# Sliding-window attention by key group, woven between the query products and the output projection: scores, values, turn within a step

## The chip, the core and the metric

The kernel runs on one core of a Trainium2 chip. The metric is the device time of one launch in microseconds (us), the median over several runs. TensorE is called PE here, VectorE DVE, ScalarE ACT, GpSimd POOL, and SyncE, which issues most DMAs, SP.

## What is computed

A trunk of two layers over 1024 tokens of width 1024 in float32. Layer 0 mixes tokens by pooling, layer 1 by attention; each also has a SwiGLU of width 2816 and a gated embedding. The change is in layer 1's attention, which reads one K/V of 4 key heads; 16 query heads of 64 columns share them in groups of 4:

```python
q = apply_rope((hn @ w_q[j]).reshape(b, s, N_HEADS, HEAD_DIM), cos, sin)
m = sliding_window_sink_attention(q, k_shared, v_shared, sinks[j]) @ w_o[j]
...
scores = jnp.einsum('bnqkgd,bnskd->bnkgqs', qb, kb) * (HEAD_DIM ** -0.5)
valid = (diff >= 0) & (diff < WINDOW) & (kpos >= 0)      # WINDOW = BLOCK = 128
probs = jax.nn.softmax(jnp.concatenate([scores, sink], axis=-1), axis=-1)[..., :-1]
out = jnp.einsum('bnkgqs,bnskd->bnqkgd', probs, vb)      # a block sees itself and the block before
```

## The kernel before

Large products are made in float32 precision by splitting each operand in a high and a low part and adding three products (`product`: hi·hi, lo·hi, hi·lo, each with 512 moving columns). "Cutting" a weight is making these parts: ACT copies the high one (`cut_hi`, `q_cut_hi`), DVE subtracts (`cut_lo`). Engines are synchronised by semaphores only, and every engine runs its instructions in the order in which its block of the program writes them; nothing is scheduled by a planner. So a wait holds all that is written behind it on that engine.

Around the change the order is:

- **Query products** (`q_pe`). 16 products of 24 matmuls, each for 128 query columns (2 heads) and 512 tokens. Product n goes to one of four PSUM banks; ACT copies it to SBUF (`q_copy`), SP swaps the halves of the heads by four small DMAs (`q_swap`), DVE multiplies by cosine and sine and adds (`q_times_cos`, `q_rotated`), which makes the turned query `qo`. Products come by key group, so the four products of group 0 are ready first. Four of the scores are put between the late products.
- **Attention.** 32 steps, one for each pair of token tile (8) and key group (4), tile by tile, with the 4 groups of a tile after one another. A step is: `scores` (PE, 4 matmuls over 64 rows, float32, shown in the trace as 8), `softmax_select`, `softmax_sink`, `softmax_row_max` (DVE), `softmax_exp` (ACT, 4 heads), `softmax_recip` (DVE), `softmax_norm` (POOL), `turn_probs` (PE, 4 transposes), `probs_copy` (ACT), `probs_before` (DVE) and `probs_own` (POOL), `values` (PE), `att_out` (ACT, which writes the result over the query in `qo`). The scores run four steps ahead, in two pairs of banks; turned probabilities and values have two banks each.
- **Output projection** (`o_pe`). 8 tiles of 48 matmuls. The first tile's parts are made by POOL during the attention (`o_first_hi`, `o_first_lo`), and its products run in two pieces: 3 of 8 blocks of rows before the last turn, 5 behind the last values (`o_pe_first`). For the other tiles ACT and DVE make the parts (`o_hi`, `o_lo`). The weight `w_o` is loaded into the slots of a ring, and cut into the place of `x_turned`, which the query products read.
- **Behind it** each tile is normalised, added to the residual `H`, which SP loads back from DRAM (`spill`) as its place held the query weights, and split for the second feed-forward stage.

The PSUM banks before: scores 0 to 3, queries 4 to 7, then turned probabilities 4 and 5, values 6 and 7, output products 2 to 5.

## Time and profile before

| what | value |
|---|---|
| time, median of 3 runs (lowest, highest) | 1946.24 us (1946.12, 1946.34) |
| span of the profiled execution | 1944.6 us |
| what lies around the span, by the median | 1.6 us |
| PE busy, by the page | 97% of the span |
| DVE, ACT, POOL busy | 71%, 46%, 23% |
| PE in the chain that ended last | 88% |

The page gives no time of the profiled execution but its span; the runs differ by 0.2 us, so that the median stands for it. Busy time of PE is from the start to the modelled end of its matmuls, which overlap, so idle time of less than some 0.2 us between matmuls does not show in it; starts are what to count by.

### The profile page before, as it was taken

To read this page: it belongs to the slowest core of one execution; us is meant where nothing else is said; L and a number is where in the kernel's file an instruction comes from. 1 tells how busy PE (TensorE), PEld (TensorE's weight loads), DVE (VectorE), ACT (ScalarE), POOL (GpSimd) and SP (SyncE) were. 2 spreads that over 40 slices of the span, in tenths; PEclk is the share of its full clock that TensorE was granted. 3 is DMA by queue.
4 is the path that set the end of the run, shared out by engine and by line. 5 is a ranking of instruction groups with operands and counts; after the bars stand their busy time and mean duration, and the time that the engine had idled before them with its cause. 6 is when DMAs were issued, how large, how long until landed. Compare 5 with 4: busy or idle time off the path is not lost.

```text
span 1944.6 us, 28061 instructions
## 1 busy us (share of the span) xinstructions
PE 1895.7 (97%) x9006; PEld 1553.0 (80%) x9006; DVE 1380.3 (71%) x2143; ACT 895.7 (46%) x1734; POOL 451.3 (23%) x480
## 2 busy tenths in 40 slices
PE   7799999999999999999999998999999999999998
PEld 7778888888888877888865787888888888888787
DVE  4987777777777787465579458777777777777863
ACT  6744443444444454343268446444444434443631
POOL 2311222222122221110036211221212222222210
PEclk9999999999999999999999999999999999999999
DMA  5333323233332351454330113323333232335201
GB/s 203 109 98 98 96 82 92 80 101 98 97 92 81 93 189 54 136 189 147 92 130 12 49 66 98 102 76 103 97 97 92 81 97 81 97 102 189 88 34 64
DMA packets 228486, 193.74 MB, mean 100 GB/s; under 512 B 13248, under 2 KB 205120, under 8 KB 228416
## 3 DMA queue, kind: packets, MB, share of 16 engines
q1 hardware_dynamic: 224144, 188.63, 30.6%
q10 hardware_dynamic: 4272, 4.21, 0.7%
q8 instruction: 40, 0.66, 0.1%
q14 instruction: 30, 0.25, 0.0%
HBM read 163.43 MB, written 16.78 MB: 93 GB/s over the span
## 4 chain that ended last, share of the span: by engine, by line
PE 88%; DVE 6%; ACT 2%; issue 2%; DMA 1%; POOL 1%; SPq 0%; DVEq 0%; ACTq 0%; POOLq 0%
PE ps L828 14%; PE ps L830 14%; PE ps L829 14%; PE ps L314 7%; PE ps L316 7%; PE ps L315 7%; PE ps L925 7%; PE ps L926 7%; PE ps L927 7%; PE ps L1667 1%; PE ps L1796 1%; PE ps L390 1%; PE ps L633 1%; DVE t_lo L1262 1%; PE ps L1746 1%
## 5 line engine op out<-in xcount | busy, mean ns | idle before, releaser
L1250 DVE TENSOR_TENSOR H<-H,ps 128x512 f32<-128x512 f32 x496 | 327.9, 685 | 112.8 <-PE ps L927 111.1
L1112 POOL TENSOR_TENSOR s_raw<-s_raw,a_raw 128x512 f32<-128x512 f32 x66 | 88.1, 1336 | 765.9 <-DVE s_lo L1163 648.8
L828 PE MATMUL ps<-t_hi,s_hi 128*128 128x512 f32 x528 | 206.3, 391 | 8.6 <-DVE t_lo L1262 5.6
L830 PE MATMUL ps<-t_hi,s_lo 128*128 128x512 f32 x528 | 205.5, 389 | 0.0
L829 PE MATMUL ps<-t_lo,s_hi 128*128 128x512 f32 x528 | 205.5, 389 | 0.0
L1001 ACT ACTIVATE m<-ps 128x512 f32<-128x512 f32 x44 | 26.4, 600 | 264.0 <-PE ps L830 261.6
L829 PE MATMUL ps<-b_lo,a_hi 128*128 128x512 f32 x352 | 137.0, 389 | 0.0
L828 PE MATMUL ps<-b_hi,a_hi 128*128 128x512 f32 x352 | 137.0, 389 | 0.0
L830 PE MATMUL ps<-b_hi,a_lo 128*128 128x512 f32 x352 | 136.9, 389 | 0.0
L925 PE MATMUL ps<-wd_hi,d_ab_hi 128*128 128x512 f32 x336 | 130.7, 389 | 0.0
L926 PE MATMUL ps<-wd_lo,d_ab_hi 128*128 128x512 f32 x336 | 130.7, 389 | 0.0
L927 PE MATMUL ps<-wd_hi,d_ab_lo 128*128 128x512 f32 x336 | 130.7, 389 | 0.0
L828 PEld LDWEIGHTS ps<-t_hi,s_hi 128*128 128x128 f32 x528 | 99.1, 188 | 31.8 <-DVE t_lo L1262 7.2
L830 PEld LDWEIGHTS ps<-t_hi,s_lo 128*128 128x128 f32 x528 | 99.1, 188 | 20.7
L829 PEld LDWEIGHTS ps<-t_lo,s_hi 128*128 128x128 f32 x528 | 99.1, 188 | 20.3
L979 ACT ACTIVATE s_hi<-s_raw 128x512 fp32r<-128x512 f32 x132 | 82.7, 627 | 55.7 <-DVE s_raw L1112 55.7
L1163 POOL TENSOR_TENSOR a_lo<-a_raw,a_hi 128x512 fp32r<-128x512 f32 x60 | 80.9, 1348 | 114.2 <-ACT a_hi L979 114.2
L314 PE MATMUL ps<-w_ple_gate_hi,xt_hi 128*128 128x512 f32 x256 | 101.6, 397 | 1.8 <-DVE H L1250 0.9
L316 PE MATMUL ps<-w_ple_gate_hi,xt_lo 128*128 128x512 f32 x256 | 99.9, 390 | 0.0
L315 PE MATMUL ps<-w_ple_gate_lo,xt_hi 128*128 128x512 f32 x256 | 99.7, 389 | 0.0
L942 ACT ACTIVATE ps<-ps 128x512 f32<-128x512 f32 x88 | 51.2, 582 | 97.6 <-PE ps L927 90.8
L1156 DVE TENSOR_TENSOR wd_lo<-wd_raw,wd_hi 128x1024 fp32r<-128x1024 f32 x88 | 91.8, 1085 | 0.0
(296 smaller groups left out, 4891.7 us busy)
## 6 DMA issues: line engine op xcount, KB each, us to landing
a_raw<-in_w_ff_gate SPq DMA_DIRECT2D x88, 256.0 KB, 2.9
a_raw<-in_w_ff_up SPq DMA_DIRECT2D x88, 256.0 KB, 3.0
s_raw<-in_w_ff_up SPq DMA_DIRECT2D x88, 256.0 KB, 2.9
s_raw<-in_w_ff_gate SPq DMA_DIRECT2D x88, 256.0 KB, 3.1
wd_raw<-in_w_ff_down SPq DMA_DIRECT2D x44, 512.0 KB, 4.3
residual_spill<-H SPq DMA_DIRECT2D x24, 512.0 KB, 2.9
raw<-in_w_ple_gate SPq DMA_DIRECT2D x16, 512.0 KB, 5.4
back<-residual_spill SPq DMA_DIRECT2D x16, 512.0 KB, 5.0
```

What stands on the lines that cost most here:

```text
L314: pe.matmul(out_, lhs[0], rhs[0], start=first, stop=False)
L315: pe.matmul(out_, lhs[0], rhs[1], start=False, stop=False)
L316: return pe.matmul(out_, lhs[1], rhs[0], start=False, stop=last)
L828: pe.matmul(ps[:, bank, :], w[0], x[0], start=fresh and k == 0, stop=False, skip_group_check=not fresh)
L829: pe.matmul(ps[:, bank, :], w[0], x[1], start=False, stop=False, skip_group_check=not fresh)
L830: last = pe.matmul(ps[:, bank, :], w[1], x[0], start=False, stop=k == 3, skip_group_check=not fresh)
L925: pe.matmul(ps[:, bank, :], a[0], wd_hi[:, b, :], start=fresh, stop=False, skip_group_check=not fresh)
L926: pe.matmul(ps[:, bank, :], a[0], wd_lo[:, b, :], start=False, stop=False, skip_group_check=not fresh)
L927: pe.matmul(ps[:, bank, :], a[1], wd_hi[:, b, :], start=False, stop=True, skip_group_check=not fresh).then_inc(F["down"], 1)
L1112: eng.tensor_tensor(form_raw(name), W_RAW[name][:, :, :], form_raw(other) if other != "A21" else W_RAW["A21"][:, :, :], op).then_inc(summe ...
L1156: dve.tensor_tensor(wd_lo[:, slots, :], wd_raw[:, slots, :], wd_hi[:, slots, :].bitcast(F32), ALU.subtract).then_inc(F["wd"], 1)
L1250: dve.tensor_tensor(dst, dst, src, ALU.add).then_inc(F["summed"], 1)
```

## The change

It does three things together.

1. The steps go by key group: step n is group n // 8 and tile n % 8. So the first 8 steps need the first 4 query products only, and the attention begins behind product 3. Each of products 4 to 15 is made in two halves of 12 matmuls, with one slot of attention behind each half. The first tile's output projection is cut into 8 pieces of 6 matmuls, which stand ahead of slots 25 to 30, 33 and 34.
2. There are 35 slots. In slot n PE makes the scores of step n, then the values of step n − 3, then the turn of step n − 2 (`att_pe`). ACT makes the output of n − 3, the copy of n − 2 and the exponentials of n (`att_act`); DVE the reciprocal of n − 1, its share of a query product, the maximum of n and the masked copy of n − 2 (`att_dve`); POOL the normalising of n − 1 and the mask of n − 2. Weight cuts are put into named slots.
3. To have room at one time: queries use two banks (4 and 5 for the first two, then 2 and 3), scores banks 4 to 7, the turned probabilities bank 0 alone and the values bank 1 alone; probabilities have 3 buffers rather than 4. So query product n waits for the rotation of n − 2, where it waited for n − 4, each turn waits until the one before it has been read, and each `values` for the `att_out` just before. `o_first` lies in the last two tiles of `H`, whose load SP now starts when the first output tile is done; the last two loads of `w_o` come ahead of the loads of `H`. ACT loads `post_gain` between slots 23 and 24.

```diff
         def q_bank(n):
-            return ps[:, 4 + n % 4, :]
+
+            return ps[:, 4 + n if n < 2 else 2 + n % 2, :]
...
+        def q_pe(pe, n, blocks=range(KD)):
+            if blocks[0] == 0:
+                if n >= 4:
+                    pe.wait_ge(q_rot, done(n - 2))
+            for k in blocks:
                 last = product(pe, q_bank(n), [w[:, k, (b % 2) * P:(b % 2 + 1) * P] for w in w_q[g % 2]],
                                [x[:, 4 * h:4 * h + 4, k, :] for x in x_turned], k == 0, k == KD - 1)
-            last.then_inc(q_product, 1)
+            if blocks[-1] == KD - 1:
+                last.then_inc(q_product, 1)
...
+        SLOTS_A = STEPS_A + 3
+        probs = [DD[f"probs{b}"] for b in range(PROBS)]
+        pt = [E["pt0"], E["pt1"]]
...
-            t, g, par = n // 4, n % 4, n % 2
+            g, t, par = n // TILES, n % TILES, n % 2
             pe.wait_ge(q_rot, done(4 * g + 1 + 2 * (t // PAIRS)))
+            if n < 2:
+                pe.wait_ge(k_copied[n], done(PAIRS - 1))
             if n >= 2:
                 pe.wait_ge(at_probs, n - 1)
...
+            if n >= PROBS:
+                act.wait_ge(at_turned, n - PROBS + 1)
...
         def turn_probs(pe, n):
             pe.wait_ge(at_normed, n + 1)
-            if n == 0:
-                pe.wait_ge(q_rot, done(LAST_Q - 2))
+            if n >= 1:
+                pe.wait_ge(at_pt_even, n)
+            for m in range(GQA):
+                last = pe.transpose(ps[:, 0, m * P:(m + 1) * P], probs[n % PROBS][:, m * PROBS_ROW:m * PROBS_ROW + P],
+                                    ident[:, :])
+            last.then_inc(at_turned, 1)
...
-            t, g = n // 4, n % 4
+            g, t = n // TILES, n % TILES
             pe.wait_ge(at_pt_even, n + 1)
             pe.wait_ge(at_pt_odd, n + 1)
             if n == 0:
-                pe.wait_ge(q_rot, done(LAST_Q - 1))
-            if n == 1:
-                pe.wait_ge(q_rot, done(LAST_Q))
-            if n >= 2:
-                pe.wait_ge(at_out, n - 1)
+                pe.wait_ge(v_copied, TILES)
+            if n >= 1:
+                pe.wait_ge(at_out, n)
...
 
-            t, g = n // 4, n % 4
+            g, t = n // TILES, n % TILES
             act.wait_ge(at_pv, n + 1)
-            act.activation(qo[:, t, g * 256:(g + 1) * 256], ps[:, 6 + g % 2, (g // 2) * 256:(g // 2 + 1) * 256], ACT.Copy
-                           ).then_inc(at_out, 1)
+            act.activation(qo[:, t, g * 256:(g + 1) * 256], ps[:, 1, 0:256], ACT.Copy).then_inc(at_out, 1)
...
         def o_hi(act, i, p):
             if isinstance(i, int) and i == 0:
                 act.wait_ge(at_turned, STEPS_A)
-            act.wait_ge(at_out, 8 * i + 4 * p + 4)
+            if isinstance(i, int) and i == 1:
+                act.wait_ge(at_pv, STEPS_A)
+            act.wait_ge(at_out, after_group(KV_HEADS - 1, 2 * i + p))
             act.wait_ge(s_o["used"][p], s_o.free("used", i))
...
+        def o_first_early(pool):
+
+            pool.wait_ge(q_product, done(11))
+            pool.wait_ge(at_out, after_group(KV_HEADS - 2, 0))
+            o_first_split(pool, slice(0, EARLY), o_first_step, 1, o_first_step)
+
+        def o_first_late(pool):
+            pool.wait_ge(at_out, after_group(KV_HEADS - 1, 0))
+            o_first_split(pool, slice(EARLY, KD), s_o["hi"][0], s_o.done("hi", 0), s_o["lo"][0])
...
+        def o_pe_first(pe, k):
+
+            if k == 0:
+                pe.wait_ge(o_first_step, 2)
+                pe.wait_ge(q_rot, done(LAST_Q))
+            if k == EARLY:
+                pe.wait_ge(s_o["lo"][0], s_o.done("lo", 0))
+            pe.wait_ge(w_ready, BASE["o"] + k + 1)
+            for c in range(2):
+                last = o_product(pe, o_first, 0, c, k)
             if k == KD - 1:
                 last.then_inc(s_o["used"][0], 1)
...
             for k in range(6, KD):
                 o_load(k)
+            sp.wait_ge(q_rot, done(LAST_Q))
+            for t in range(TILES - 2):
+                h_in(t, h_back)
+            sp.wait_ge(s_o["used"][0], s_o.done("used", 0))
+            for t in range(TILES - 2, TILES):
+                h_in(t, h_back_last)
...
-            softmax_norm(pool, 0)
-            for n in range(STEPS_A):
-                if n + 1 < STEPS_A:
-                    softmax_norm(pool, n + 1)
-                probs_own(pool, n)
-                if n == STEPS_A // 2:
-                    o_first_hi(pool)
-                if n == STEPS_A // 2 + 2:
-                    o_first_lo(pool)
+            for n in range(SLOTS_A):
+                if 0 <= n - 1 < STEPS_A:
+                    softmax_norm(pool, n - 1)
+                if 0 <= n - 2 < STEPS_A:
+                    probs_own(pool, n - 2)
+                if n == 20:
+                    o_first_early(pool)
+                if n == 28:
+                    o_first_late(pool)
...
             def o_cut_hi(k):
+                act.wait_ge(q_product, done(13 if k < TILES // 2 else LAST_Q))
                 cut_hi(act, BASE["o"], k, w_o[0][:, k, :])
...
+            def att_act(n, between=()):
+                for work, j in between:
+                    work(j)
+                if 0 <= n - 3 < STEPS_A:
+                    att_out(act, n - 3)
+                if 0 <= n - 2 < STEPS_A:
+                    probs_copy(act, n - 2)
+                if n < STEPS_A:
+                    softmax_exp(act, n)
...
+            for m in range(4):
+                q_copy(act, m)
+            for m in range(4, len(Q_STEPS)):
+                n = 2 * (m - 4)
+                att_act(n, {4: [(query_cut, 4)], 5: [(query_cut, 5)], 8: [(query_cut, 6)], 9: [(query_cut, 7)],
+                            14: [(o_cut_hi, 0)], 15: [(o_cut_hi, 2)]}.get(m, ()))
+                q_copy(act, m)
+                att_act(n + 1, {14: [(o_cut_hi, 1)], 15: [(o_cut_hi, 3)]}.get(m, ()))
+                if m == 9:
+                    act.wait_ge(w_ready, BASE["q"] + KD)
+                    gain_row("ffn1", I["ffn_pre_g"][1])
+            act.wait_ge(q_rot, done(LAST_Q))
+            row_load(act, post_gain, I["mix_post_g"][1], post_gain_loaded)
+            for n in range(24, SLOTS_A):
+                att_act(n, {24: [(o_cut_hi, 4)], 26: [(o_cut_hi, 5)], 28: [(o_cut_hi, 6)], 30: [(o_cut_hi, 7)]}.get(n, ()))
+
+            staggered(act, [(1, not_first(lambda i, p: o_hi(act, i, p))),
...
+            def att_dve(n, query=None, m=None, cuts=()):
+
+                if 0 <= n - 1 < STEPS_A:
+                    softmax_recip(dve, n - 1)
+                if query:
+                    query(dve, m)
+                if n < STEPS_A:
+                    softmax_select(dve, n)
+                    softmax_sink(dve, n)
+                    softmax_row_max(dve, n)
+                if 0 <= n - 2 < STEPS_A:
+                    probs_before(dve, n - 2)
+                for work, j in cuts:
+                    work(j)
+
+            for m in range(4):
+                q_times_cos(dve, m)
+                if m < 3:
+                    q_rotated(dve, m)
+                if m == 0:
+                    place_sinks()
+            for m in range(4, len(Q_STEPS)):
+                n = 2 * (m - 4)
+                att_dve(n, q_rotated, m - 1, {4: [(query_cut, 4)], 5: [(query_cut, 5)], 8: [(query_cut, 6)],
+                                              9: [(query_cut, 7)], 14: [(o_cut_lo, 0)], 15: [(o_cut_lo, 2)]}.get(m, ()))
+                att_dve(n + 1, q_times_cos, m, {14: [(o_cut_lo, 1)], 15: [(o_cut_lo, 3)]}.get(m, ()))
+            for n in range(24, SLOTS_A):
+                att_dve(n, q_rotated if n == 24 else None, LAST_Q,
+                        {24: [(o_cut_lo, 4)], 26: [(o_cut_lo, 5)], 28: [(o_cut_lo, 6)], 30: [(o_cut_lo, 7)]}.get(n, ()))
...
+            def last_rows_ready(i, p):
+                dve.wait_ge(h_back_last, 32)
+
+            staggered(dve, [(1, not_first(lambda i, p: o_lo(dve, i, p))),
...
-            for n in range(len(Q_STEPS)):
-                if n == 9:
-                    pe.wait_ge(s_kv["lo"][1], s_kv.done("lo", PAIRS - 1))
-                    scores(pe, 0)
-                if n == 11:
-                    scores(pe, 1)
-                if n >= 14:
-                    scores(pe, n - 12)
-                q_pe(pe, n)
-                if n == 0:
+            def att_pe(n):
+
+                if n < STEPS_A:
+                    scores(pe, n)
+                if 0 <= n - 3 < STEPS_A:
+                    values(pe, n - 3)
+                if 0 <= n - 2 < STEPS_A:
+                    turn_probs(pe, n - 2)
+
+            for m in range(4):
+                q_pe(pe, m)
+                if m == 0:
                     kv_turn(pe, PAIRS - 1, 1)
-            pe.wait_ge(v_copied, TILES)
-            for n in range(STEPS_A):
-                if n == STEPS_A - 1:
-                    o_pe_first(pe, range(EARLY))
-                turn_probs(pe, n)
-                if n + 4 < STEPS_A:
-                    scores(pe, n + 4)
-                if n >= 1:
-                    values(pe, n - 1)
-            values(pe, STEPS_A - 1)
-
-
-            staggered(pe, [(0, lambda i, p: o_pe(pe, i, p))], head=False, tail=False, unrolled=True)
+            pe.wait_ge(s_kv["lo"][1], s_kv.done("lo", PAIRS - 1))
+            for m in range(4, len(Q_STEPS)):
+                q_pe(pe, m, range(KD // 2))
+                att_pe(2 * (m - 4))
+                q_pe(pe, m, range(KD // 2, KD))
+                att_pe(2 * (m - 4) + 1)
+            for n in range(24, SLOTS_A):
+                for k in {25: (0,), 26: (1,), 27: (2,), 28: (3,), 29: (4,), 30: (5,), 33: (6,), 34: (7,)}.get(n, ()):
+                    o_pe_first(pe, k)
+                att_pe(n)
+
+
+            staggered(pe, [(0, not_first(lambda i, p: o_pe(pe, i, p)))], head=False, tail=False, unrolled=True)
             ffn(1)
             staggered(pe, ple_parts[1], head=False, unrolled=True)
 
```

How PE's order moves, first at a step in the middle (a `kT` row is scores, a `V` row values, an `ident` row the turn; `x3` is the other three matmuls of the group). Before:

```order
L1667 MATMUL ps<-kT,qo 128x256 [waits att_probs,q_rotated]
L1667 MATMUL ps<-kT,qo 128x256 x3
L1796 MATMUL ps<-pt,V 64x256 [waits att_out,att_pt_odd,att_pt_even]
L1796 MATMUL ps<-pt,V 64x256 x3
L1746 MATMUL ps<-ident,probs 128x128 [waits att_pt_odd,att_pt_even,att_normed]
L1746 MATMUL ps<-ident,probs 128x128 x3
L1667 MATMUL ps<-kT,qo 128x256 [waits att_probs,q_rotated]
L1667 MATMUL ps<-kT,qo 128x256 x3
```

And now, at a slot between two halves of a query product:

```order
L317 MATMUL ps<-x_turned_lo,w_q_hi 128x512
L318 MATMUL ps<-x_turned_hi,w_q_lo 128x512
L1677 MATMUL ps<-kT,qo 128x256 [waits att_probs,q_rotated]
L1677 MATMUL ps<-kT,qo 128x256 x3
L1792 MATMUL ps<-pt,V 64x256 [waits att_out,att_pt_odd,att_pt_even]
L1792 MATMUL ps<-pt,V 64x256 x3
L1747 MATMUL ps<-ident,probs 128x128 [waits att_pt_even,att_normed]
L1747 MATMUL ps<-ident,probs 128x128 x3
L316 MATMUL ps<-x_turned_hi,w_q_hi 128x512
```

The turn now has the values ahead of it, and behind it is a product of queries. Each slot of the 24 reads like this from slot 3 on.

PE at the end of the attention, before; `lo1` is the low part of output tile 1:

```order
L1746 MATMUL ps<-ident,probs 128x128 [waits att_pt_odd,att_pt_even,att_normed]
L1746 MATMUL ps<-ident,probs 128x128 x3
L1796 MATMUL ps<-tmp,V 64x256 [waits att_out,att_pt_odd,att_pt_even]
L1796 MATMUL ps<-tmp,V 64x256 x3
L1796 MATMUL ps<-pt,V 64x256 [waits att_out,att_pt_odd,att_pt_even]
L1796 MATMUL ps<-pt,V 64x256 x3
L314 MATMUL ps<-w_o_hi,o_first_hi 128x512 [waits weights_ready]
L315 MATMUL ps<-w_o_lo,o_first_hi 128x512
L316 MATMUL ps<-w_o_hi,o_first_lo 128x512
```

And now, the same place, from the last turn on:

```order
L1747 MATMUL ps<-ident,probs 128x128 [waits att_pt_even,att_normed]
L1747 MATMUL ps<-ident,probs 128x128 x3
L316 MATMUL ps<-w_o_hi,o_first_hi 128x512 [waits weights_ready]
L317 MATMUL ps<-w_o_lo,o_first_hi 128x512
L318 MATMUL ps<-w_o_hi,o_first_lo 128x512
L316 MATMUL ps<-w_o_hi,o_first_hi 128x512
L317 MATMUL ps<-w_o_lo,o_first_hi 128x512
L318 MATMUL ps<-w_o_hi,o_first_lo 128x512
L1792 MATMUL ps<-pt,V 64x256 [waits att_out,att_pt_odd,att_pt_even]
L1792 MATMUL ps<-pt,V 64x256 x3
L316 MATMUL ps<-w_o_hi,xt_hi 128x512 [waits added1,lo1]
L317 MATMUL ps<-w_o_lo,xt_hi 128x512
```

Before, five pieces of the first output tile (30 matmuls) followed the last values; now none does, and output tile 1 stands right behind them.

ACT at the last `att_out` rows, before:

```order
L1806 ACTIVATE qo<-ps 128x256 [waits att_pv]
L1774 ACTIVATE pt<-ps 128x4x128 [waits att_pv,att_p_turned]
L1806 ACTIVATE qo<-ps 128x256 [waits att_pv] x2
L605 DMA post_gain<-in_mix_post_g 128x1024 [waits att_pv]
L286 ACTIVATE w_o_hi<-raw 128x1024 [waits raw_loaded5]
L286 ACTIVATE w_o_hi<-raw 128x1024 [waits raw_loaded0]
L1819 ACTIVATE xt_hi<-qo 128x1024 [waits used1,att_out,att_p_turned]
```

And now:

```order
L1801 ACTIVATE qo<-ps 128x256 [waits att_pv]
L1772 ACTIVATE pt<-ps 128x4x128 [waits att_pv,att_p_turned]
L1801 ACTIVATE qo<-ps 128x256 [waits att_pv]
L1772 ACTIVATE pt<-ps 128x4x128 [waits att_pv,att_p_turned]
L1801 ACTIVATE qo<-ps 128x256 [waits att_pv]
L1816 ACTIVATE xt_hi<-qo 128x1024 [waits used1,att_out,att_p_turned]
```

Before, ACT had both last weight cuts between the last output and the high part of tile 1; now it has nothing there.

And ACT between slots 23 and 24, now:

```order
L1724 ACTIVATE probs,sums<-ps,small 128x129 x3
L609 DMA post_gain<-in_mix_post_g 128x1024 [waits q_rotated]
L288 ACTIVATE w_o_hi<-raw 128x1024 [waits raw_loaded3,q_product_ready]
L1801 ACTIVATE qo<-ps 128x256 [waits att_pv]
L1772 ACTIVATE pt<-ps 128x4x128 [waits att_pv,att_p_turned]
L1724 ACTIVATE probs,sums<-ps,small 128x129 [waits att_p_turned,att_neg_max]
L1724 ACTIVATE probs,sums<-ps,small 128x129 x3
```

The DMA of `post_gain` has moved up to here from behind the last `att_out`, and with it a wait for the last rotated query product.

## Rows read from the trace of the kernel before

**Rows 1.** The page: the span, and the chain that ended last, by engine.

```profile
span 1944.6 us, 28061 instructions
...
PE 88%; DVE 6%; ACT 2%; issue 2%; DMA 1%; POOL 1%; SPq 0%; DVEq 0%; ACTq 0%; POOLq 0%
```

**Rows 2.** Windows: stretch, length, busy us (instructions) of each engine, PEclk, DMA share, GB/s.

```profile
899.20:992.04 92.84, 92.84 (x424) 75.04 (x422) 51.47 (x96) 23.66 (x66) 2.08 (x2) 1.00 0.28 77
992.04:1090.69 98.65, 93.01 (x658) 57.97 (x657) 76.57 (x163) 78.12 (x298) 54.46 (x64) 1.00 0.19 68
1000.00:1010.00 10.00, 8.12 (x62) 4.93 (x60) 8.81 (x20) 9.10 (x39) 6.32 (x8) 1.00 1.01 406
1091.00:1175.00 84.00, 84.00 (x397) 70.10 (x396) 47.32 (x51) 35.27 (x61) 15.50 (x33) 1.00 0.18 63
1175.00:1200.00 25.00, 19.84 (x105) 15.97 (x104) 23.04 (x23) 16.68 (x21) 2.59 (x3) 1.00 0.46 148
```

**Rows 3.** Waits of PE during the attention: us in total, times, longest.

```profile
PE ps L1667 <- ACT probs L1719: 3.4, 7, 0.7
```

**Rows 4.** PE in order of time, a step of attention: start us, us, what.

```profile
1066.46 1.14 PE L1667 MATMUL ps<-kT,qo 64*128 64x256 f32 x8
1067.52 1.08 PE L1796 MATMUL ps<-pt,V 128*64 128x256 f32 x8
1068.54 0.66 PE L1746 MATMUL ps<-ident,probs 128*128 128x128 f32 x4
1069.13 1.13 PE L1667 MATMUL ps<-kT,qo 64*128 64x256 f32 x8
```

**Rows 5.** PE in order of time, scores between query products.

```profile
985.09 0.39 PE L316 MATMUL ps<-x_turned_hi,w_q_lo 128*128 128x512 f32 x1
985.40 1.13 PE L1667 MATMUL ps<-kT,qo 64*128 64x256 f32 x8
...
987.04 0.39 PE L316 MATMUL ps<-x_turned_hi,w_q_lo 128*128 128x512 f32 x1
```

**Rows 6.** PE in order of time, four transposes ahead of the first query product.

```profile
898.94 0.60 PE L1513 MATMUL ps<-ident,k_rot 128*128 128x128 f32 x4
899.29 0.48 PE L314 MATMUL ps<-x_turned_hi,w_q_hi 128*128 128x512 f32 x1
```

**Rows 7.** PE in order of time: first matmul of five pieces, first of tile 1.

```profile
1083.75 0.50 PE L314 MATMUL ps<-w_o_hi,o_first_hi 128*128 128x512 f32 x1
...
1090.69 0.39 PE L314 MATMUL ps<-w_o_hi,xt_hi 128*128 128x512 f32 x1
```

**Rows 8.** DVE in order of time: the rotations of query products 1, 2 and 3.

```profile
916.74 0.69 DVE L1619 TENSOR_TENSOR tmp<-tmp,turned_sin 128x512 f32<-128x512 f32 x1 [4.23 <-DMA tmp<-q_raw]
...
921.54 0.69 DVE L1621 TENSOR_TENSOR qo<-ps,tmp 128x512 f32<-128x512 f32 x1
...
926.31 0.69 DVE L1619 TENSOR_TENSOR tmp<-tmp,turned_sin 128x512 f32<-128x512 f32 x1 [3.17 <-DMA tmp<-q_raw]
```

**Rows 9.** ACT in order of time: copies of query products 1 and 3, a cut.

```profile
910.93 0.60 ACT L1598 ACTIVATE q_raw<-ps 128x512 f32<-128x512 f32 x1 [4.37 <-PE ps L316]
...
921.81 0.60 ACT L1598 ACTIVATE q_raw<-ps 128x512 f32<-128x512 f32 x1 [4.84 <-PE ps L316]
...
927.75 1.70 ACT L299 ACTIVATE w_q_hi<-raw,gain 128x256 fp32r<-128x256 f32 x4
```

**Rows 10.** ACT in order of time: exponentials and output of a step.

```profile
1067.39 0.37 ACT L1719 ACTIVATE probs<-ps,small 128x129 f32<-128x129 f32 x1 [0.22 <-DVE small L1705]
...
1068.78 0.40 ACT L1806 ACTIVATE qo<-ps 128x256 f32<-128x256 f32 x1
```

**Rows 11.** Groups by line: low part of tile 0, both parts of tile 1.

```profile
L1837 POOL TENSOR_TENSOR o_first_lo<-qo,o_first_hi 128x1024 fp32r<-128x1024 f32 x1 | 2.4, 2367 | 0.0
...
L1824 DVE TENSOR_TENSOR xt_lo<-qo,xt_hi 128x1024 fp32r<-128x1024 f32 x1 | 1.2, 1221 | 0.0
...
L1819 ACT ACTIVATE xt_hi<-qo 128x1024 fp32r<-128x1024 f32 x1 | 1.0, 1040 | 0.0
```

More of the change, by code:

```diff
@@ L1648, in trunk @@
         STEPS_A = TILES * KV_HEADS
-        probs = [DD[f"probs{g}"] for g in range(KV_HEADS)]
-        pt = [tmp[:, :].rearrange("p (k c) -> p k c", k=KD), E["pt1"]]
+        SLOTS_A = STEPS_A + 3
+        probs = [DD[f"probs{b}"] for b in range(PROBS)]
+        pt = [E["pt0"], E["pt1"]]
         mask = B["mask"]
@@ L1857, in o_pe @@
         def o_pe(pe, i, p):
-            if i == 0 and p == 0:
-                return o_pe_first(pe, range(EARLY, KD))
             pe.wait_ge(s_o["lo"][p], s_o.done("lo", i))
```

196 lines of the change are left out of this document (53 added, 143 removed).

## The prediction

> **What bounds the kernel now.** First the page: a span of 1944.6 us, and PE makes up 88% of the chain that ended last [rows 1]. So the change is worth what it takes off PE's way from the first query product (899.29) to the second tile of the output projection (1090.69), 191.4 us. Then the windows [rows 2]. In the stretch of query products PE is busy throughout (92.84 of 92.84 us) and ACT and DVE have room (23.66 and 51.47 us). In the attention PE shows 93.01 of 98.65 us, and ACT (78.12) and DVE (76.57) are nearly full. The view of waits says that PE waits there most for the exponentials (3.4 us in 7 waits) [rows 3]. Behind it, in the output stage, PE is busy 84.00 of 84.00 us; at its end, from 1175 to 1200, PE is idle again, but there the normalising of the last tile is awaited, and nothing of that moves [rows 2]. One stage has spare time on the engines that the next one lacks; weaving them is the point where time can be won.
>
> **PE's work, before and after.** Matmuls of 512 columns: from 1083.75 to 1090.69 there are 30, the first of a run costing about 0.12 more, so (6.94 − 0.12)/30 = 0.227 us each [rows 7]. A step of attention: scores 1.06, values 1.02, turn 0.59 when scores or values follow, 2.67 in all [rows 4]. Scores between query matmuls: from 985.09 to 987.04 less three matmuls, 1.95 − 0.68 = 1.27, thus 0.21 more than inside the attention [rows 5]. Four transposes with a 512-column matmul behind them take 0.35, not 0.59 [rows 6]. So a full slot between two halves costs 1.27 + 1.02 + 0.35 = 2.64 us: the weave costs PE nothing per slot.
>
> Before, without stalls: 384 query matmuls 87.2, the K transposes 0.5, four scores alone 5.1, 28 scores 29.7, 32 values 32.6, 32 turns 18.7, 48 matmuls of the first output tile 11.1; in all 184.9. The stage takes 191.4, so 6.5 us are stalls; the windows show 5.6 of them, since the modelled ends hide the short ones.
>
> After: 87.2 + 0.5 + 10.9; slots 3 to 23 and 25 to 30, 27 × 2.64 = 71.3; slots 0, 1 (1.27 each), 2 (1.6), 24 (2.6), 31 (2.8), 32 (1.5), 33 (1.6) and 34 (1.1) 13.7; in all 183.6. If PE never waited, the change would win 191.4 − 183.6 = 7.8 us. The rest of the sum is what PE still waits for.
>
> **Slots 3 to 23: nothing.** A pair of slots and one query product take 5.4 + 5.3 = 10.7 us. I follow ACT, in its order. The exponentials of a step take 1.39 us to the next instruction, its output 0.40 [rows 10], its copy and a query copy 0.60 each (forms of 128x512, [rows 9]); together 2 × 2.39 + 0.6 = 5.4 of 10.7. DVE has per pair 6 passes of 0.69 [rows 8] for the attention, 3 for the query, and four small ones: about 7. Each result has a slot of slack: the masked copy of a step is done about 2.4 us before its values. The cuts of later query weights (1.7 on ACT [rows 9]) and the cuts of `w_o` fit into this.
>
> **The start: 2.0 us.** Product 4 must now wait for rotation 2, as there are two query banks. Rotation 2 ends at 921.54 + 0.69 = 922.2 [rows 8]; product 3 ends at 921.5 (its copy starts 0.3 later [rows 9]). Stall 0.7. Then the first steps crowd, on the clock of the trace. Rotation 3 ends at 926.31 + 1.42 = 927.7 [rows 8] and stands ahead of the first maximum on DVE; this one has a pass more, for the block before the first, and four dependent operations take 2.3: 930.1. ACT: exponentials of 0 to 931.6, copy of product 4 to 932.2. DVE: cosine, then the maximum of 1, 934.4. ACT: exponentials of 1 to 935.9, the second cut 1.7 to 937.7 [rows 9], only then the copy of step 0, 938.3. DVE is by then in rotation 4 and the maximum of 2 (939.1), so the masked copy of step 0 is done at 939.8. PE, starting product 4 at 922.35, has done four half products of 2.8, scores 0 to 3 and one turn by 938.5, and wants the values of 0. Stall 1.3. After that PE is not held until slot 24.
>
> **Slots 24 to 26: 2.1 us.** Slot 24 has no product ahead of it. From its start: copy and masked copy of step 21 take 1.4 to 1.5, the scores only 1.07, so the values wait 0.4. ACT's exponentials of 23 end at 2.1; DVE's cut of `w_o` (1.22, a pass of 1024 columns as the low part of a tile [rows 11]) ends at 2.5, the reciprocal of 23 follows, then rotation 15 to 4.1. PE's first output piece waits for it (its banks are the query's): the turn ended at 2.9, so 1.3. ACT waits for the same rotation before it issues `post_gain`. ACT then issues its DMA (a few tenths, estimated at no more than an output's 0.40 [rows 10]), cuts (1.04 [rows 11]), outputs and copies, so the values of step 22 come 0.4 late. In slots 25 to 30 the piece of 6 matmuls gives 1.36 us, a slot is 4.0 us, ACT has at most 3.5 of work and DVE 3.6: no stall.
>
> **Slots 31 to 34 and the join: 5.1 us.** With no pieces in slots 31 and 32, exponentials, copy, maximum and masked copy lie in PE's way again. From the start of slot 30: ACT's last cut and output end at 3.9, its copy of 28, whose turn ends at 4.1, at 4.8; the masked copy is done at 5.5, the values of 28 are wanted at 5.2: 0.4. DVE then has the last low cut to 6.65, the reciprocal of 30, three operations for the maximum of 31 to 8.2, and only then the masked copy of 29, 8.85; PE wants its values at 7.2, after the turn: 1.7. In slots 33 and 34 a piece of 1.4 us covers the same chain but for 0.1. Then the join. Before, five pieces (6.9 us) lay between the last values and tile 1 [rows 7], and tile 1's parts were made under them. Now nothing lies there: 0.1 to ACT, output 0.40 [rows 10], high part 1.04, low part 1.22 [rows 11], 0.2 of hand-overs: 2.95 us in which PE stands still. It is the dearest single item and the surest. I found no cover for it: tile 1's parts lie in place of the probabilities, so they may not start before the last turn, and ACT has the last output ahead of them.
>
> **Other moves: nothing.** `H` comes back in two lots, six tiles when the last rotation is done and two when tile 0 is. The last lot is wanted six output tiles later (48 × 0.227 = 10.9 us each). It stands ahead of the feed-forward loads on SP, as all eight stood ahead of them before. ScalarE's table load happens once, as before, in ACT's idle time. POOL's splits for tile 0 (the longer one 2.4 us [rows 11]) lie in slots 20 and 28, where POOL's results have slack; one such stop holds up a step of attention now, which is in the 6.5 us.
>
> **Sum.** 183.6 + 2.0 + 2.1 + 5.1 = 192.8 against 191.4: 1.4 us slower. Span 1944.6 + 1.4 = 1946.0, and with the 1.6 us around it **1947.6 us**, against the median of 1946.24. A measurement can tell about 0.2% (3.9 us) from no change, so this counts as within it. Bounds: the unknown stalls are those of the start, 24 to 26 and 31 to 32, 6.2 us in all. At least they are nothing: 1941.4. At most each is doubled, 1953.8; the nearest measure is the 6.5 us lost in 32 steps before, which these 6.2 resemble, so I take the sum as worked out.
>
> **Rivals.**
> - *The weave runs clean*: DVE and ACT are further ahead than I reckon, and only the join stalls. 183.6 + 2.95, so 4.8 us faster, 1941.4. For it: ACT is at half load. Against: the three places are those where a wait is behind a long instruction in a fixed order. 0.12.
> - *The swap becomes a loop* (slower). With two banks each product needs a copy, a swap, a rotation, a maximum and an exponential on two in-order engines before the next copy: 0.6 + 3.9 + 1.4 + 1.5 + 1.4 = 8.8 us in a pair of 10.7; 3.9 is from the end of copy 3 to its rotation [rows 8, 9]. It decides from a swap of 5.8 us. Swap 1, with two weight loads ahead of it, took 5.2 (911.53 to 916.74 [rows 8, 9]). At 6.5 us it is 0.7 us in each of 11 pairs, 7.7 more: 1955.3. 0.1.
> - *The clock falls.* The granted clock is 1.00, that is 2.4 GHz, in every stretch, also in the ten microseconds in which PE was busy 8.12 only [rows 2]. The change has no stall longer than 3 us. Were 1.2 GHz granted through slots 24 to 34, PE's 35 us of work there would double: 1983. 0.02. The Trainium skill (TensorE: Matmul & The Clock Gate, "A second HAM failure mode: psum-queue depth-cycling") warns of just this, that short idles between groups cycling through PSUM banks make the clock oscillate; the trace so far does not agree: its attention has such idles at 1.00 [rows 2, 3].
> - *The stage's gain or loss doesn't arrive*: the output stage is held by something other than PE, for instance the feed-forward loads, so that 1 us more or less is absorbed: 1946.2. Against: PE is busy 84.00 of 84.00 us there [rows 2]. 0.06.
>
> **Chances.** My sum 0.7, clean 0.12, loop 0.1, clock 0.02, absorbed 0.06. Faster by over 0.2% is most of "clean" (0.1); the rest of it, where the gain is under 3.9 us, counts as the same. Slower: loop and clock (0.12), and of my sum the tail in which the stalls other than the join are 40% larger or more (0.08): 0.2. Within 0.2%: 0.7. The range leaves out the loop, the clock and little of the sum: 1941.0 to 1953.0.
>
> **What would show it.** Right: tile 1 of the output starts 192 to 193 us behind the first query product; 2.9 to 3 us of idle PE ahead of it, ended by the low part; a stall of 0.7 at product 4; no PE idle between slots 4 and 23; a wait for the rotated query ahead of the first output piece; 1 to 2 us ahead of the values in slot 32. Wrong: PE waits for scores or values in most of the woven slots (then the weave costs), or the 0.35 for a turn ahead of a 512-column matmul doesn't hold for the probabilities ((0.59 − 0.35) × 27 = 6.5 us more), or PE idles less than 2 us at the join.

## The result, and the profile after

| | before | after |
|---|---|---|
| median of 5 runs (lowest, highest), us | 1946.24 (1945.83, 1946.61) | 1953.68 (1949.36, 1954.09) |
| profiled execution: span (time), us | 1944.6 | 1947.2 (1949.36) |
| first query product to output tile 1 | 191.4 | 194.1 |

The ratio is 1.0032, 95% interval [1.002, 1.0045]: 6.2 us slower. The profiled execution is the shortest of the five, 2.6 us of span over before; the others lie 2.3 to 4.7 us higher, where before scatters by 0.8. So there are two questions: where the 2.6 us come from, and what most executions have that this one has not.

"Stage" means below the stretch from the first query product to output tile 1. Between the two profiled executions the stage is 2.7 us longer, the way from output tile 1 to the end 0.8 us longer, and the first product starts 0.85 us earlier (898.44 for 899.29). This start varies between executions: the 14 traces of this case have it from 898.4 to 899.6.

The page of the changed kernel, its first line and the chain that ended last ([rows 1] of before):

```profile
span 1947.2 us, 28073 instructions
...
PE 88%; DVE 6%; issue 2%; ACT 1%; DMA 1%; POOL 1%; SPq 0%; DVEq 0%; ACTq 0%; POOLq 0%
```

Windows over the changed stage (columns as in [rows 2]); it was 899.29 to 1090.69 before:

```profile
898.40:1092.50 194.10, 186.43 (x1079) 129.61 (x1077) 130.85 (x253) 105.27 (x367) 63.34 (x69) 1.00 0.24 70
```

PE in order of time, the first query product and the rows in which PE waited; in brackets how long it was idle and what ended it:

```profile
898.44 0.48 PE L316 MATMUL ps<-x_turned_hi,w_q_hi 128*128 128x512 f32 x1
...
921.57 0.47 PE L316 MATMUL ps<-x_turned_hi,w_q_hi 128*128 128x512 f32 x1 [0.62 <-DVE qo L1628]
...
938.73 1.08 PE L1792 MATMUL ps<-pt,V 128*64 128x256 f32 x8 [0.69 <-DVE pt L1766]
...
1050.28 1.08 PE L1792 MATMUL ps<-pt,V 128*64 128x256 f32 x8 [0.38 <-DVE pt L1766]
...
1052.82 0.47 PE L316 MATMUL ps<-w_o_hi,o_first_hi 128*128 128x512 f32 x1 [0.86 <-issue]
...
1055.84 1.08 PE L1792 MATMUL ps<-pt,V 128*64 128x256 f32 x8 [0.34 <-DVE pt L1766]
...
1079.22 1.08 PE L1792 MATMUL ps<-pt,V 128*64 128x256 f32 x8 [0.38 <-DVE pt L1766]
...
1082.53 1.08 PE L1792 MATMUL ps<-pt,V 128*64 128x256 f32 x8 [1.64 <-DVE pt L1766]
...
1092.52 0.50 PE L316 MATMUL ps<-w_o_hi,xt_hi 128*128 128x512 f32 x1 [2.68 <-DVE xt_lo L1821]
...
1183.30 1.61 PE L522 MATMUL ps<-ident,tmp 128*128 128x128 f32 x8 [2.16 <-DVE tmp L511]
...
1211.86 0.50 PE L832 MATMUL ps<-t_hi,s_hi 128*128 128x512 f32 x1 [2.02 <-ACT ps L1010]
```

What to see: between 939 and 1050 us not one wait, so the weave does what it is meant to. The eight waits of the stage are 7.6 us, the work is 194.1 − 7.6 = 186.5 us, and the windows' busy time agrees (186.43). The last two rows lie outside the change, in the start of the feed-forward. Before, the same product as the last row waited less:

```profile
1209.67 0.50 PE L828 MATMUL ps<-t_hi,s_hi 128*128 128x512 f32 x1 [1.40 <-ACT ps L1006]
```

The turn at 1183.30 lasts 1.61 us; the turns before it last 1.03. The windows say why, their PEclk column falls:

```profile
1182.00:1184.00 2.00, 0.70 (x5) 0.70 (x6) 1.90 (x4) 1.53 (x2) 0.00 (x0) 0.93 0.84 291
1184.00:1186.00 2.00, 2.00 (x12) 2.00 (x11) 1.71 (x1) 1.05 (x2) 0.00 (x0) 0.50 1.06 358
1186.00:1188.00 2.00, 2.00 (x15) 2.00 (x15) 1.83 (x3) 0.67 (x2) 1.27 (x1) 0.72 1.01 382
1188.00:1190.00 2.00, 2.00 (x14) 1.75 (x13) 1.86 (x4) 1.17 (x2) 0.00 (x0) 1.00 0.86 253
```

0.50 is the lower level, 1.2 GHz. Here it cost little, as DVE's parts were awaited anyway. Another stretch of this kind stood at 82 us. In the trace of before there is none ahead of its last matmul, though PE waited there for 2.7 us as well:

```profile
80.28 1.09 PE L519 MATMUL ps<-ident,tmp 128*128 128x128 f32 x8 [2.69 <-DVE tmp L508]
```

### The profile page after: what moved, and what is told of

It reads as the page before. It is cut to its first block, busy times and chain, and to the rows that moved or that the text cites. A ratio compares the mean times of both kernels' runs of the same rounds, so it can differ in the third digit from the quotient of the medians.

```text
span 1947.2 us, 28073 instructions
## 1 busy us (share of the span) xinstructions
PE 1898.8 (98%) x9006; PEld 1552.4 (80%) x9006; DVE 1382.3 (71%) x2137; ACT 899.3 (46%) x1734; POOL 457.4 (23%) x482
## 4 chain that ended last, share of the span: by engine, by line
PE 88%; DVE 6%; issue 2%; ACT 1%; DMA 1%; POOL 1%; SPq 0%; DVEq 0%; ACTq 0%; POOLq 0%
PE ps L832 14%; PE ps L834 14%; PE ps L833 14%; PE ps L316 7%; PE ps L318 7%; PE ps L317 7%; PE ps L931 7%; PE ps L930 7%; PE ps L929 7%; PE ps L1792 2%; PE ps L1677 1%; PE ps L393 1%; PE ps L1747 1%; PE ps L637 1%; DVE w_ple_gate_lo L292 1%
```

## The experiments

The theories: **A**, the clock falls to its lower level in some places of some executions; **B**, the attention itself stalls longer in those; **C**, it was the chip. Later **F**, a packet of an instruction queue (a DMA that brings instructions to an engine) slows a load. "Before" is the kernel before, timed beside each version on the same chip. Times are medians of 7 to 11 runs with lowest and highest, but for one kernel; "scatter" is the highest less the lowest.

**1. again.** The changed kernel unchanged.

> The changed kernel itself, once more. Theory A (clock): the trace of the changed kernel has the stalls of the sum and a span 2.6 us above before, but the median of its runs is 7.4 above; the 4 to 5 us between are moments at half the granted clock, which fall in some executions. Then the runs scatter over 2 us or more, the medians differ by 5 to 8 us, and a profile whose time is 1951 or more has, beside the same attention stage (194 us from the first query product to output tile 1), stretches with a granted clock under 1.0 that are not in the first profile. Theory B (work): a slow execution has longer stalls in the attention, that is a stage of 196 to 199 us at a clock of 1.00. Theory C (chip): the difference was of that chip; here the changed kernel is 2 to 3 us above before and scatters under 1 us.

1952.36 (1949.91 to 1958.12) against 1946.27 (ratio 1.0031, [1.0021, 1.0042]). This trace is of a 1953.14 execution. Its stage is 194.0 us at the same waits, so B falls for this execution; C falls too, as C expected 2 to 3 us over before and a scatter under 1 us, and 6.1 and 8.2 us were measured. Output tile 1 and the windows around it and around 1214:

```profile
1093.11 0.79 PE L316 MATMUL ps<-w_o_hi,xt_hi 128*128 128x512 f32 x1 [2.68 <-DVE xt_lo L1821]
```

```profile
1092.00:1094.00 2.00, 0.89 (x2) 0.80 (x3) 1.25 (x2) 1.76 (x3) 0.74 (x2) 0.70 1.01 376
1094.00:1096.00 2.00, 2.00 (x6) 1.52 (x6) 2.00 (x2) 0.00 (x0) 0.00 (x0) 0.50 1.12 310
...
1216.00:1218.00 2.00, 2.00 (x6) 1.51 (x6) 2.00 (x3) 0.67 (x2) 0.00 (x0) 0.50 0.00 0
```

Six matmuls in two microseconds, where full speed gives nine. The tile's first turn comes 17.90 us behind the tile's start (1111.01), in the first trace 16.48 (1109.00): 1.4 us lost. The same at 1216. That is A, at two places where PE works without a pause and cannot catch up.

**2. join_fill.** Ten idle matmuls behind slot 34: `keep_busy(pe, 10, 4)`.

> The changed kernel with 10 small idle matmuls of PE into an unused bank behind the last values, so that PE does not stand still in the 2.68 us ahead of output tile 1. They should be done before the low part is there, so no time is lost by them. Theory A with the join as the place of the cause: no drop of the granted clock from there to 1200 us, and a median 2 to 5 us below that of the unchanged kernel in this call. Theory A with another place (the feed-forward's start, or the kernel's beginning), or theory B: the same time within 1 us, and the low clock near 1184 may still be there.

1952.17 (1949.37 to 1954.96). Idle time at the join 0.25, no low clock there in the trace, but one at 1184. The median is the same within 0.2 us, where A with the join as the one place of the cause expected it 2 to 5 us lower: that form of A does not hold. Whether the fill gave back a part is open, for the mean of the 7 runs is 0.8 us below that of the 8 of "again", at a scatter of 5.6 and 8.2 us.

**3. hi_early.** The high part of tile 1 goes ahead of the last output on ACT:

```diff
             def att_act(n, between=()):
+                if n == SLOTS_A - 1:
+                    o_hi(act, 0, 1)
                 if 0 <= n - 3 < STEPS_A:
                     att_out(act, n - 3)
...
-            staggered(act, [(1, not_first(lambda i, p: o_hi(act, i, p))),
+            staggered(act, [(1, lambda i, p: o_hi(act, i, p) if 2 * i + p >= 2 else None),
```

> ACT makes the high part of output tile 1 ahead of the last att_out, when it idles 1.92 us, rather than behind it. The sum's join term was 2.95 us and came as 2.68: it should shrink to 0.3 to 0.8 us, the end by 2.0 to 2.3 us, in every execution. If the median of the changed kernel is high through idle time of PE at the join that lowers the clock (theory A there), the gain is larger than 2.3, up to 6. If output time is absorbed later (the rival of the prediction), under 1 us.

```profile
1090.74 0.50 PE L316 MATMUL ps<-w_o_hi,xt_hi 128*128 128x512 f32 x1 [0.37 <-DVE xt_lo L1821]
```

Join 2.68 to 0.37, stage 191.75, 1949.65 (1947.69 to 1952.44; ratio 1.0018, [1.0009, 1.0027]): 2.7 us less than "again". The stage accounts for 2.2 of these 2.7 us. The prediction said that it had found no cover for the join; one instruction moved was the cover.

**4. hi_cut.** Also the last cut of `w_o` from slot 30 to slots 33 (ACT) and 32 (DVE).

> hi_early, and the cut of the last block of w_o moved from slot 30 to slots 32 (DVE) and 33 (ACT), where both idle. If the 0.38 and 1.64 us ahead of the values in slots 31 and 32 come from DVE's 1.22 us subtraction standing ahead of the masked copies and the reciprocal of slot 31, they shrink together by about 1.2 us, and the span is 3.2 to 3.5 us below the changed kernel's. If they come from the chain of a step itself (scores, maximum, exponentials, normalising, turn), by less than 0.4 us; piece 7 may then wait for its cut, which gives back up to 0.5.

The wait in slot 32 went from 1.63 to 1.44, that in slot 31 stayed 0.38, and tile 1 came 7.68 us behind the values of slot 32 (7.67 in hi_early). So the cut makes 0.2 us of these waits, and the step's own chain the rest. The trace of this run shows the chain in slot 32, from the turn to the values:

```profile
1080.94 0.66 PE L1747 MATMUL ps<-ident,probs 128*128 128x128 f32 x4
...
1081.64 0.60 ACT L1772 ACTIVATE pt<-ps 128x512 f32<-128x512 f32 x1 [0.20 <-PE ps L1747]
...
1082.27 0.69 DVE L1766 TENSOR_TENSOR pt<-ps,mask 128x512 f32<-128x512 f32 x1
...
1083.04 1.08 PE L1792 MATMUL ps<-pt,V 128*64 128x256 f32 x8 [1.44 <-DVE pt L1766]
```

These are 2.1 us, and in this slot PE has nothing to put beside the turn. The median, 1948.37, is 1.3 below hi_early; its trace has a low clock at 1182 only, none at 1210, and I put the 1.3 down to that without having shown it.

**5. before_same** and **6. before_idle**, in which PE waits for nine small memsets of POOL ahead of output tile 1.

> The kernel before itself, once more, for a second trace of it. Its feed-forward starts as the changed kernel's does, with PE idle 2.15 us at 1181 us and 1.40 us at 1209 us. If the chip lowers the clock there in either kernel, this trace may show a stretch under 1.00 near 1184 or 1212, and its runs should then lie in two groups 1.4 us apart. If the stall at 1209 is 1.9 to 2.3 us here too, that of the changed kernel (2.0) is scatter of the weight loads; if it is 1.4 again, the change made it longer.

> The kernel before, with about 2.5 us of idle PE put in ahead of output tile 1: nine small memsets of POOL behind each other, which PE waits for. Nothing else is changed. Theory A (idle PE at the join lets the clock fall for some 3.4 us in part of the executions): the lowest time rises by the idle, 2.3 to 2.8 us, the median by 3.5 to 5, and the scatter from under 1 us to 2 or more. Rival: what scatters is the feed-forward's start or the weave; here the median rises by the idle alone and the scatter stays under 1 us.

before_same: 1946.14, scatter 1.2; its wait near 1209 is 1.34, and no low clock. So the changed kernel's 2.0 is no scatter: its own trace and those of again, join_fill, hi_early and hi_cut have 1.9 to 2.3. before_idle: PE was idle for 1.56 us, not for the 2.5 that were meant, so that this run does not test A at the join's length. 1947.67, 1.5 us over before_same and 1.8 over the other runs of before, scatter 2.1: it cost about its own length.

**7. before_idle27.** The same with 16 memsets.

> The kernel before with 16 rather than 9 memsets of POOL ahead of output tile 1: PE idle there for 2.6 to 2.7 us, as at the changed kernel's join; with 9 it was 1.56, the median rose by 1.5 and the scatter was that of before. Theory A with a length of idle from which it acts: median 3 to 5 us above before, scatter over 2 us, the trace perhaps with a low clock behind 1093. Rival (the weave or the feed-forward's start makes the scatter): median 2.6 to 2.8 above, scatter 1 to 2.

```profile
1093.51 0.47 PE L314 MATMUL ps<-w_o_hi,xt_hi 128*128 128x512 f32 x1 [2.65 <-POOL small L2101]
```

```profile
1094.00:1096.00 2.00, 2.00 (x6) 1.58 (x6) 1.19 (x2) 0.00 (x0) 0.81 (x2) 0.51 0.45 126
1096.00:1098.00 2.00, 2.00 (x7) 1.53 (x7) 1.54 (x2) 0.33 (x1) 0.00 (x0) 0.64 0.00 0
```

1949.39 (1947.65 to 1951.16) against 1945.82: 3.6 us for 2.65 us of idle time, scatter 3.5. The kernel before, given the changed kernel's idle time and little else, shows a low clock behind it and the greater scatter, where before_idle and before_same had 2.1 and 1.2 in as many runs. The excess is 0.9 us in the median, within what A expected (3 to 5 us); the ratio, 1.0017 [1.0008, 1.0026], is 1.6 to 5.1 us, so the median alone does not exclude the bare 2.65, and it is the trace and the scatter that speak for A.

**8. pieces_last.** All pieces of the first output tile behind slot 34.

> The changed kernel with all 8 pieces of the first output tile behind slot 34, none between slots 25 and 34. How long is a slot of this tail that nothing covers? If the step's own chain (turn, copy, masked copy, values; scores, maximum, exponentials) limits it to 4.0 us, PE idles 1.4 us in each of six slots and 1.6 in each of the last three, the pieces' 10.9 us cover the join's 2.7, and the kernel is 5 to 6 us longer. If a bare slot takes 3.0 to 3.3 us, it is 0 to 2 us longer. With many idles of over 1 us between slots, theory A expects drops of the clock in the tail, 1.4 us each.

1957.16 in its one run, stage 199.9 us, 5.9 more. Slots 25 to 34 wait 2.83, 0, 0.38, 0.57, 0.67, 1.07, 0.38, 1.63, 1.44 and 1.44 us: from the values of one bare slot to those of the next 3.1 to 3.8. All waits of the stage are 12.1 us for 7.6; the other 1.4 of the 5.9 go with a low clock from 1058 to 1061, behind the 2.83. The 5 to 6 us that were expected came by luck: slots are shorter than 4.0, but the first wait, which I had not counted, and the clock made the rest. Low clock also at 82, 1192 and 1220.

**9. best.** hi_early, and pieces in halves over slots 25 to 34, and product 4 in bank 1:

```diff
+            return ps[:, {0: 4, 1: 5, 2: 2, 3: 3, 4: 1}.get(n, 2 + (n + 1) % 2), :]
...
+    {25: (0, 1), 26: (2,), 27: (3, 4), 28: (5,), 29: (6, 7), 30: (8,), 31: (9,), 32: (10, 11), 33: (12, 13), 34: (14, 15)}
```

> The changed kernel with hi_early; the 8 pieces of the first output tile halved into 16 and spread over slots 25 to 34 (2, 1, 2, 1, 2, 1, 1, 2, 2, 2), in slot 25 behind the scores; and query product 4 in the free bank 1, so that product 5 waits for rotation 2 and product 6 for rotation 3. By the stalls measured: 0.62 at product 4 gone, 0.86 and 0.34 at the first piece gone, 0.38 and 1.6 in slots 31 and 32 down to 0.3 together, join 0.4. That is 3.5 us less than hi_early at most, 2.3 if slots 26 and 28 have less slack than the 0.8 to 1.0 us that I read: a span of 1942 to 1943.5 without a drop of the clock. Theory A: with no idle of PE over 0.7 us in the attention the median comes within 1 us of the lowest time, near 1944.5. Rival (the dips come in the feed-forward's start whatever stands ahead): the scatter stays 2 to 3 us, the median 1945.5 to 1946.5.

1946.32 (1944.98 to 1949.86), as before (ratio 1.0004, [0.9995, 1.0013]); stage 189.75. PE's waits in it:

```profile
939.29 1.08 PE L1794 MATMUL ps<-pt,V 128*64 128x256 f32 x8 [1.56 <-DVE pt L1767]
...
1056.39 1.08 PE L1794 MATMUL ps<-pt,V 128*64 128x256 f32 x8 [1.25 <-DVE pt L1767]
```

The waits in slots 31 and 32 are gone (2.0 us). But the 0.62 at product 4 has become part of 1.56 at 939.29, and 0.87 and 0.34 have become 1.25 at 1056.39: in hi_early these two rows start at 939.26 and 1056.38. PE waited earlier or later for the same DVE chain. So 2.0 of the 3.5 us hoped for came. The scatter is still 4.9, the wait at 1208 is 2.09, with a low clock behind it: the median came where the rival had it (1945.5 to 1946.5), by which the dips of the feed-forward's start come whatever stands ahead, though its scatter was to be 2 to 3. A's expectation of 1944.5 was not tested as meant, for waits of over 0.7 us were still there.

**10. after_fetch** and **11. best_fetch.** What holds the product at 1212 of the changed kernel is ACT, ACT is held at 1209 by DVE, and DVE waited at 1202 for a load of `s_raw`. The DMA view from this load's issue on (1198.77 to 1202.77); `q14 instruction` is the instruction queue:

```profile
q1 hardware_dynamic: 588, 0.29, 25.9%
q14 instruction: 1, 0.01, 0.5%
issues: line engine op xcount, KB each, median us to landing
s_raw<-in_w_ff_up SPq DMA_DIRECT2D x1, 256.0 KB, 3.6
```

In the traces of the kernel before and its versions no such packet lies within this load, and DVE uses what it brings 2.9 to 3.0 us after its issue. The edit shifts DVE's instructions:

```diff
+            for j in range(7):
+                dve.memset(small[:, 50 + j:51 + j], 0.0)
```

> The changed kernel with 7 tiny memsets of DVE into unused columns behind the last masked copy, where DVE idles. A packet of the instruction queue runs in the changed kernel's traces within the load of s_raw issued near 1199 us, which then takes 3.5 to 3.9 us to be used rather than 3.0, and the product behind it waits 2.0 us at 1212, before 1.3 to 1.4. In the kernel before this packet comes at 1191. Both stand at about the 822nd instruction of DVE, and the changed kernel has 6 fewer of them ahead. Theory F: with 7 added the packet comes near 1192 again, the wait near 1212 is 1.2 to 1.5 us, and the lowest time falls by 0.5 to 0.8 us; if the 2 us of idle there also let the clock fall in part of the executions, the median falls by 1 to 2 us. Rival: the load is slower for another reason (order of the loads of H, place in DRAM); the wait stays 2.0 and the time the same.

> The last version (best) with the same 7 memsets. Theory F: wait near 1208 from 2.09 to 1.3 to 1.5 us, lowest time from 1945.0 to 1944.3, median from 1946.3 to 1944.8 to 1945.5, that is 0.5 to 1 us below before, and no low clock near 1210. Rival: unchanged.

The packet came at 1190 (best_fetch) and 1197 (after_fetch), 5 us ahead of the load. The DMA view of after_fetch from 1201.4 to 1205.3 us, with the load issued at 1202.36, then PE's wait in after_fetch and in best_fetch:

```profile
q1 hardware_dynamic: 743, 0.36, 32.9%
issues: line engine op xcount, KB each, median us to landing
s_raw<-in_w_ff_up SPq DMA_DIRECT2D x1, 256.0 KB, 2.9
```

```profile
1214.72 0.50 PE L832 MATMUL ps<-t_hi,s_hi 128*128 128x512 f32 x1 [1.28 <-ACT ps L1010]
```

```profile
1207.69 0.50 PE L832 MATMUL ps<-t_hi,s_hi 128*128 128x512 f32 x1 [1.23 <-ACT ps L1010]
```

F holds: 2.0 to 1.3 in both, no low clock behind it. From the load's issue to the product are 12.3 to 12.5 us in the seven traces without the packet in it and 13.0 to 13.4 in the seven with it. after_fetch 1950.88 (1948.22 to 1952.24; ratio 1.0023, where "again" had 1.0031); it keeps the join's 2.68, and its trace the low clock at 1094. best_fetch 1944.94 (1944.21 to 1945.97) against 1945.82: from 0.4 above before (best) to 0.9 below, and the scatter from 4.9 to 1.8.

**12. final.** DVE's subtraction for block 3 of `w_o` from slot 23 to 24, the later ones behind it.

> best_fetch with DVE's subtraction for block 3 of w_o moved from slot 23 to slot 24 and those behind it one place on (slots 24, 26, 28, 30, 31). In the trace of best_fetch DVE works without a gap from 1050.1 to 1058 us, the 1.22 us subtraction at 1050.70 ahead of rotation 15, the maximum of step 24 and the masked copy that the values of step 22 wait for (1.24 us). If that is the chain, this wait falls to 0 to 0.3 us and the kernel is 0.9 to 1.2 us shorter than best_fetch: median 1943.7 to 1944.1, or 1.8 to 2.2 us below before. If rotation 15 waits for its swap by DMA instead, under 0.4 us are gained, and it is 0.9 to 1.3 below before; a stall of up to 0.3 us may come in slots 32 to 34. As in best_fetch the scatter should stay under 2 us, with no low clock near 1210 us.

1944.53 (1943.21 to 1946.72) against 1946.01; ratio 0.9993, [0.9984, 1.0002]. The wait went from 1.24 to 0.90 and the stage from 189.72 to 189.38: the size of the second case, but not its cause. In this trace DVE idles 0.70 us ahead of the reciprocal at 1051.97, which waits for ACT's exponentials of step 23, and rotation 15 follows at 1052.06 without a wait for its swap; from there to the masked copy at 1055.79 DVE has no gap. The scatter is 3.5, not under 2. This version has the lowest median against before, 1.5 us below it, though its interval, as best_fetch's ([0.9985, 1.0004]), does not exclude no difference, and the two cannot be ranked.

## Why the prediction was right in its direction and wrong in its size

1947.6 us was forecast, 1.4 over before, and "within 0.2%" given 0.7. It is slower, as forecast, but by 6.2 us (3.9 to 8.8), and in "again" by 6.0 us: the outcome "slower by over 0.2%", which was given 0.2. The range ended at 1953.0, between the two medians, 1953.68 and 1952.36. Step by step:

- **PE's work** was to be 183.6 and was 186.5. A bare turn ahead of a 512-column matmul takes 0.42, not the 0.35 of the K transposes [rows 6], as the rows below show (10.64 − 10.22). A woven slot with its half product takes 5.42 in the mean rather than 5.36, one with a piece 4.05 rather than 4.00: 1.6 us over 27 slots. The pieces of slots 33 and 34 take 0.2 more each, as a run of 512-column matmuls behind a turn starts slowly and no scores there include it. The rest lies in the first and last slots.

```profile
1008.14 1.13 PE L1677 MATMUL ps<-kT,qo 64*128 64x256 f32 x8
1009.21 1.08 PE L1792 MATMUL ps<-pt,V 128*64 128x256 f32 x8
1010.22 0.66 PE L1747 MATMUL ps<-ident,probs 128*128 128x128 f32 x4
1010.64 0.48 PE L316 MATMUL ps<-x_turned_hi,w_q_hi 128*128 128x512 f32 x1
...
1013.59 0.70 PE L1677 MATMUL ps<-kT,qo 64*128 64x256 f32 x4
```

- **The stalls** came where they were put and were smaller: start 1.3 (2.0), slots 24 to 26 1.6 (2.1), slots 31 to the join 4.7 (5.1); 7.6 for 9.2. With the work, the stage was 194.1 for 192.8: the sum was mis-sized by 1.3 us, two errors of 2.9 and 1.6 us against each other.
- **Two of the stalls were not reckoned rightly.** At the start, the terms named (4 × 2.8, 4 × 1.27 and 0.35 behind 922.35) end at 939.0, not at 938.5, which leaves 0.8 of the 1.3 us; 0.69 were measured. In slot 32 the 1.7 us came as 1.64, but by luck: the last cut of `w_o`, to which the prediction put the wait down, makes 0.2 of it (hi_cut), and the chain of turn, copy and masked copy the rest.
- **"Other moves: nothing"** failed. The change shortens DVE's program ahead of this load by 6 instructions, which moves an instruction fetch into a load on the critical path: 0.7 us from its issue to the product, shown by after_fetch and best_fetch.
- **"The clock falls"** had 0.02, at the price of a whole tail at 1.2 GHz; and the join's 2.95 us were priced at their length alone. In fact single stretches behind idle times are low, at a price of 1.4 us at tile 1 and 1.6 us at 1212. I had reasoned from waits of up to 0.7 us [rows 3] that nothing falls; the 2.95 us had no row of their kind in the attention. The trace of before has three such waits elsewhere (2.69, 2.68 and 2.15 us) with 1.00 behind each, so that this one execution could not have shown it. The Trainium skill (TensorE: Matmul & The Clock Gate, "A second HAM failure mode: psum-queue depth-cycling") says that frequent short idles between groups over cycling banks make the clock oscillate. The trace does not agree: the stage has 1.00 throughout in the first trace, eight waits of it included; the falls come behind single longer ones.
- The rivals: no clean weave, no swap loop (no wait of product 5 or later), and nothing absorbed: what hi_early took off the stage (2.2 us) came through to the median (2.7).

An account of the 6.3 us by which the runs of "again" lie above before in the mean: stage 2.7, late load 0.7, around the span 0.4 (below), low clock behind the join 1.4 in two of the three traces of the changed kernel with that join unfilled, so some 0.9, and behind the wait at 1212 1.6 in four of seven traces, so some 0.9. These are 5.6. The first three are measured; the last two are estimates from few traces, and 0.7 us stay open.

## What to carry to other kernels

An idle time of the bounding engine can cost more than its length: before letting PE idle for some 2 us or more in the middle of a stretch that it bounds, look for the instruction that ends the wait and what stands ahead of it in its engine's order. A stall that is taken from one instruction is gained only if the chain behind it is not the same one; compare start times, not lengths of waits. When a change seems to act far behind itself, compare the transfers there, instruction fetches included.

## What was unexpected of the hardware

**Low clock behind idle PE.** In how many of the 14 traces the granted clock fell to 0.50 (1.2 GHz) in the last half microsecond of an idle time of PE or up to 1.5 us behind it, by the place:

| place, idle time ahead of it | low clock behind it |
|---|---|
| 80 us, 2.7 us | 8 of 14 |
| 87 us, 2.7 us, where that at 80 had none | 0 of 6 |
| output tile 1, 2.65 to 2.68 us | 3 of 4 |
| pieces_last, first piece's slot, 2.83 us | 1 of 1 |
| turn at 1179 to 1190, 2.15 us | 8 of 14 |
| 1208 to 1218, 1.9 to 2.3 us | 4 of 7 |
| the same, 1.2 to 1.4 us | 0 of 7 |
| slot 32 (1.4 to 1.6) and before_idle (1.56) | 0 of 8 |

What decides between two executions of one program I did not find. At 1208 to 1218 it costs 1.6 us: from there to the end of the span are 736.7 to 736.8 us with it (4 traces), 734.8 to 735.4 without (10). At 80 us it is nearly hidden: from the turn there to the next are 6.77 us in before and as much in the first trace, which has it, and at most 7.0 in the others. Behind the turn at 1179 to 1190 it costs between nothing and 0.6 us, and I did not find by what. From this turn to the product at 1208 to 1218, the traces without the packet in the load of `s_raw` take 28.0 to 28.4 us where the clock stayed up (before, before_same, before_idle) and 28.1 to 28.9 where it fell; those with the packet take 28.7 to 28.9 and 28.4 to 28.8. So the 0.7 us of the load show whole in the start times of best_fetch (28.13, where best has 28.81), but not in those of after_fetch (28.88, where the first trace of the changed kernel has 28.56 and that of "again" 28.92).

**A single instruction packet within a load.** Of 14 traces, seven have it in the load of `s_raw` near 1200 and wait 1.9 to 2.3 us behind it, seven have not and wait 1.2 to 1.4. DVE uses what the load brings 3.5 to 3.9 and 2.8 to 3.0 us after its issue. Why one packet of 8 KB costs a load of 256 KB half a microsecond or more stays open. Which instruction count brings it there is read off, not derived: in every one of the 14 traces it comes behind the 1318th or 1319th instruction that keeps DVE busy, with the seven memsets counted (the expectation of after_fetch names the 822nd; counted from the start of the trace it is this one). The load is issued behind the 1323rd in before, the 1317th in the changed kernel and the 1324th in after_fetch.

**Around the span.** The time outside the span is 1.7 to 1.9 us in before and its two versions and in the three with the seven memsets, and 2.1 to 2.2 in the changed kernel and its five other versions. The memsets took this 0.4 us away as well; why, no run here shows.
